# Silu through tanh with two VectorE products, and 1/rms through a power on GpSimd, in a two-layer hybrid decoder step

**Profiler page.** How to read it: one execution, slowest core, us unless ns; L and a number is a source line. 1 busy time by engine, 2 the same in 40 slices (tenths; PEclk the granted TensorE clock), 3 DMA queues, 4 the chain that set the end, 5 groups by cost and what they waited for, 6 DMA issues and landing times.

```text
span 2414.3 us, 42425 instructions; the slowest of 8 cores (2411.5 to 2414.3 us)
## 1 busy us (share of the span) xinstructions
PE 2324.4 (96%) x15519; PEld 1478.1 (61%) x15536; DVE 899.7 (37%) x1810; ACT 628.2 (26%) x1448; POOL 291.0 (12%) x513
## 2 busy tenths in 40 slices
PE   6999999999999997999999999989999999979998
PEld 3555655666666665666656665556666666656665
DVE  3222587522242226222432238762223322362224
ACT  4111154311121114212231114432111211151111
POOL 1001143000100000001000013400000001030000
PEclk9999999999999998999999999999999999989999
DMA  7538432444444442434564534354443544334442
GB/s 166 82 60 139 62 44 42 72 78 75 75 70 80 72 78 45 97 67 77 106 150 68 91 58 72 55 71 71 70 70 54 97 68 72 54 62 80 68 73 75
DMA packets 68408, 184.96 MB, mean 77 GB/s; under 512 B 9616, under 2 KB 18256, under 8 KB 67920
## 3 DMA queue, kind: packets, MB, share of 16 engines
q0 software_dynamic: 53568, 157.34, 40.5%
q1 hardware_dynamic: 14640, 24.90, 3.5%
HBM read 329.58 MB, written 11.99 MB: 141 GB/s over the span
## 4 chain that ended last, share of the span: by engine, by line
PE 85%; DVE 8%; issue 3%; ACT 2%; DMA 1%; DVEq 0%; ACTq 0%; SPq 0%; POOL 0%; POOLq 0%
PE ps_gupair L311 68%; PE ps_bk L311 17%; DVE sb_hT L708 2%; DVE sb_st L807 1%; DVE sb_rp L775 1%; DMA sb_wring<-wgu 1%; DVE sb_xs L882 1%; DMA sb_xs<-xin 0%; DVE sb_reg L833 0%; DVE sb_xs L716 0%; DVEq L281 0%; DVE sb_ovl L757 0%; DVE sb_xs L682 0%; ACT sb_sqr L533 0%; DVE sb_rp L771 0%
## 5 line engine op out<-in xcount | busy, mean ns | idle before, releaser
L311 PE MATMUL ps_gupair<-sb_hT,sb_wring 128*128 128x384 bf16 (+4 forms) x8688 | 1338.9, 317 | 8.7 <-DVE sb_hT L708 4.8
L311 PEld LDWEIGHTS ps_gupair<-sb_hT,sb_wring 128*128 128x128 bf16 x8688 | 852.6, 98 | 490.3 <-issue 21.8
L675 DVE TENSOR_TENSOR sb_ovl<-sb_rp,ps_gupair 128x384 bf16<-128x384 f32 (+4 forms) x528 | 279.2, 529 | 971.6 <-PE ps_gupair L311 967.2
L526 ACT ACTIVATE sb_rp<-ps_gupair 128x384 f32<-128x384 f32 (+4 forms) x528 | 248.2, 470 | 994.3 <-PE ps_gupair L311 994.0
L311 PE MATMUL ps_bk<-sb_ovl,sb_wring 128*128 128x384 bf16 (+4 forms) x2312 | 374.5, 315 | 2.0 <-DVE sb_xs L876 2.0
L311 PE MATMUL ps_gupair<-sb_ovl,sb_wring 128*128 128x384 bf16 (+4 forms) x2312 | 374.4, 315 | 1.1 <-DVE sb_xs L876 0.5
L311 PEld LDWEIGHTS ps_bk<-sb_ovl,sb_wring 128*128 128x128 bf16 x2312 | 226.1, 98 | 127.5 <-issue 3.2
L311 PEld LDWEIGHTS ps_gupair<-sb_ovl,sb_wring 128*128 128x128 bf16 x2312 | 226.1, 98 | 126.3 <-issue 1.7
L910 POOL DMA_DIRECT2D sb_wring<-wgu x176 | 93.6, 533 | 1208.8 <-PE ps_gupair L311 1068.3
L545 ACT ACTIVATE sb_rp<-sb_xs 128x384 f32<-128x384 f32 (+4 forms) x168 | 84.2, 501 | 430.5 <-DVE sb_xs L682 430.3
L708 DVE SCALAR_TENSOR_TENSOR sb_hT<-sb_xs,sb_cst,ps_bk 128x384 bf16<-128x384 f32 (+4 forms) x280 | 148.7, 584 | 28.7 <-ACT ps_bk L555 28.5
(11 more groups left out here) (122 smaller groups left out, 824.3 us busy)
## 6 DMA issues: line engine op xcount, KB each, us to landing
sb_wring<-wgu POOLq DMA_DIRECT2D x176, 512.0 KB, 5.9
sb_wring<-wd POOLq DMA_DIRECT2D x128, 352.0 KB, 5.4
sb_wring<-wmi POOLq DMA_DIRECT2D x46, 256.0 KB, 5.6
sb_wring<-wmo POOLq DMA_DIRECT2D x16, 256.0 KB, 4.5
sb_xs<-xin SPq DMA_DIRECT2D x4, 768.0 KB, 17.7
y_main<-sb_xs SPq DMA_DIRECT2D x8, 384.0 KB, 2.5
sb_xs<-xin SPq DMA_DIRECT2D x4, 400.0 KB, 7.7
sb_xs<-xin SPq DMA_DIRECT2D x1, 1536.0 KB, 6.3
```

Of the source, the lines that this page charges most:

```text
L311: return self.e.matmul(out, lhsT=lhsT, rhs=rhs, start=start, stop=stop)
L526: self.e.activation(out=M.rp[:, sl.i, 0:n], in_=M.bank[ug.i][:, 0:n], func=AF.Silu).then_inc(S.silu.h, S.silu.tick((g.i, f, j, s.idx)))
L675: self.e.tensor_tensor(out=M.aT[:, j, s.c0:s.c1], in0=M.rp[:, sl.i, 0:n], in1=M.bank[uu.i][:, 0:n], op=ALU.mult).then_inc(S.a.h, S.a.tick( ...
```

**Starting point.**

| what | before |
|---|---|
| time, median of 3 runs | 2416.18 us (2416.05 to 2417.04) |
| the profiled execution's own time | 2415.87 us |
| its span (slowest core) | 2414.3 us |
| spans of the 8 cores | 2411.5 to 2414.3 us |
| mean granted clock of TensorE, by die | 0.990 and 0.989 |
| TensorE busy | 2324.4 us (96%) |
| VectorE busy | 899.7 us (37%) |
| ScalarE busy | 628.2 us (26%) |
| GpSimd busy | 291.0 us (12%) |
| ScalarE table loads | 37, mean 1283 ns |

**Reference program.**

```
def rmsnorm(x, g):
    y = x * lax.rsqrt(jnp.mean(x * x, axis=-1, keepdims=True) + RMS_EPS)
    return y * g

def swiglu(x, w_gate, w_up, w_down):
    return (jax.nn.silu(x @ w_gate) * (x @ w_up)) @ w_down

for layer in range(2):
    x = x + 0.5 * swiglu(rmsnorm(x, g[0]), ...)     # D_FF = 2816
    x = x + mix(rmsnorm(x, g[1]))
    x = x + 0.5 * swiglu(rmsnorm(x, g[2]), ...)
return rmsnorm(x, final_gain), ...
```

**Patch.** Tanh and Identity take the places of Silu, Ln and Exp. The gate tile in PSUM is now read again by VectorE, which forms (1 + tanh(g/2)) g and then the product with the up tile; the down rows are added with 0.25 in place of 0.5. The mean square plus epsilon goes to a new SBUF tile, where GpSimd raises it to the power -1/2; the normalising products read it there. The preloads of Ln and Silu are gone, and one of Tanh stands at the start. The weight ring has 14208 elements per partition in place of 17024 (a gate and up tile takes 2048, half a down row 1408), which makes room for the new tile.

```diff
-RB = 17024
+RB = 14208
...
+        self.rs = sb("rs", (4, SW), F32)
+        self.mhalf = sb("mhalf", (1,), F32)
...
+    def R(self, u):
+        return self.rs[:, (5, 6, 7, 1).index(u.i)]
...
 class ScalarE: evac
-        self.e.activation(out=M.rp[:, sl.i, 0:n], in_=M.bank[ug.i][:, 0:n], func=AF.Silu).then_inc(...)
+        self.e.activation(out=M.rp[:, sl.i, 0:n], in_=M.bank[ug.i][:, 0:n], func=AF.Tanh, scale=0.5).then_inc(...)
 class ScalarE: stat
         self.wait_ge(S.sums, n)
-        self.e.activation(out=r, in_=r, func=AF.Ln, bias=EPS, scale=1.0).then_inc(S.ln.h, S.ln.tick(key))
-        self.wait_ge(S.ln, key)
-        self.e.activation(out=r, in_=r, func=AF.Exp, scale=-0.5).then_inc(S.r.h, S.r.tick(key))
+        self.e.activation(out=M.R(u)[:, 0:s.n], in_=M.bank[u.i][:, 0:s.n], func=AF.Identity, bias=EPS, scale=1.0).then_inc(S.ln.h, ...)
 class VectorE: evac
         self.wait_ge(S.silu, (g.i, f, j, s.idx))
         self.wait_ge(S.up, (g.i, f, j, s.idx))
+        self.wait_ge(S.gate, (g.i, f, j, s.idx))
...
-        self.e.tensor_tensor(out=M.aT[:, j, s.c0:s.c1], in0=M.rp[:, sl.i, 0:n], in1=M.bank[uu.i][:, 0:n], op=ALU.mult)
+        t, key = M.rp[:, sl.i, 0:n], (g.i, f, j, s.idx)
+        self.e.scalar_tensor_tensor(out=t, in0=t, scalar=1.0, in1=M.bank[ug.i][:, 0:n], op0=ALU.add, op1=ALU.mult).then_inc(S.a2.h, ...)
+        self.wait_ge(S.a2, key)
+        self.e.tensor_tensor(out=M.aT[:, j, s.c0:s.c1], in0=t, in1=M.bank[uu.i][:, 0:n], op=ALU.mult)
 class VectorE: h, y_out, pool_hist, sample_row
-        in1=M.bank[u.i][:, ...]
+        in1=M.R(u)[:, ...]
+class GpSimd: stat
+        r = M.R(u)[:, 0:s.n]
+        self.wait_ge(S.ln, key)
+        self.wait_ge(S.cset, "dmy")
+        self.e.tensor_tensor(out=r, in0=r, in1=M.mhalf[:, 0:1].broadcast_to([128, s.n]), op=ALU.pow).then_inc(S.r.h, S.r.tick(key))
 class Program: evac
-        ug.rel, uu.rel, sl.rel = (self.S.silu, key), (self.S.a, key), (self.S.a, key)
+        ug.rel, uu.rel, sl.rel = (self.S.a2, key), (self.S.a, key), (self.S.a, key)
 class Program: ffn, rows_out, run
-        self.preload(AF.Ln)
-                        if silu and p is nsubs[1]:
-                            self.preload(AF.Silu)
-        self.preload(AF.Silu)
+        self.preload(AF.Tanh)
```

More of the change, by code:

```diff
@@ L525, in evac @@
         self.wait_ge(S.gate, (g.i, f, j, s.idx))
-        self.e.activation(out=M.rp[:, sl.i, 0:n], in_=M.bank[ug.i][:, 0:n], func=AF.Silu).then_inc(S.silu.h, S.silu.tick((g.i, f, j, s.idx)))
+        self.e.activation(out=M.rp[:, sl.i, 0:n], in_=M.bank[ug.i][:, 0:n], func=AF.Tanh, scale=0.5).then_inc(S.silu.h, S.silu.tick((g.i, f, j, s.idx)))
     def square(self, nm, s, k, sl, n):
@@ L549, in stat @@
         M, S = self.M, self.S
-        key = (nm.g.i, nm.ni, s.idx)
-        r = M.bank[u.i][:, 0:s.n]
         self.wait_ge(S.sums, n)
-        self.e.activation(out=r, in_=r, func=AF.Ln, bias=EPS, scale=1.0).then_inc(S.ln.h, S.ln.tick(key))
-        self.wait_ge(S.ln, key)
-        self.e.activation(out=r, in_=r, func=AF.Exp, scale=-0.5).then_inc(S.r.h, S.r.tick(key))
+        self.e.activation(out=M.R(u)[:, 0:s.n], in_=M.bank[u.i][:, 0:s.n], func=AF.Identity, bias=EPS, scale=1.0).then_inc(S.ln.h, S.ln.tick((nm.g.i, nm.ni, s.idx)))
     def preload(self, func, i):
@@ L653, in begin @@
         self.e.memset(M.onesD[:, :], 1.0 / 1024.0).then_inc(S.cset.h, S.cset.tick("ones"))
+        self.e.memset(M.mhalf[:, :], -0.5).then_inc(S.cset.h, S.cset.tick("mhalf"))
         self.e.memset(M.dmy[:, :], 1.0).then_inc(S.cset.h, S.cset.tick("dmy"))
@@ L674, in evac @@
             self.wait_ge(S.z, (g.i, 2, KC - 1))
-        self.e.tensor_tensor(out=M.aT[:, j, s.c0:s.c1], in0=M.rp[:, sl.i, 0:n], in1=M.bank[uu.i][:, 0:n], op=ALU.mult).then_inc(
-            S.a.h, S.a.tick((g.i, f, j, s.idx)))
+        t, key = M.rp[:, sl.i, 0:n], (g.i, f, j, s.idx)
+        self.e.scalar_tensor_tensor(out=t, in0=t, scalar=1.0, in1=M.bank[ug.i][:, 0:n], op0=ALU.add, op1=ALU.mult).then_inc(S.a2.h, S.a2.tick(key))
+        self.wait_ge(S.a2, key)
+        self.e.tensor_tensor(out=M.aT[:, j, s.c0:s.c1], in0=t, in1=M.bank[uu.i][:, 0:n], op=ALU.mult).then_inc(S.a.h, S.a.tick(key))
     def down_add(self, g, f, m, s, u):
@@ L681, in down_add @@
         self.wait_ge(S.y, (g.i, f, m, s.idx))
-        self.e.scalar_tensor_tensor(out=M.X(s, m), in0=M.bank[u.i][:, 0:n], scalar=0.5, in1=M.X(s, m), op0=ALU.mult, op1=ALU.add).then_inc(
+        self.e.scalar_tensor_tensor(out=M.X(s, m), in0=M.bank[u.i][:, 0:n], scalar=0.25, in1=M.X(s, m), op0=ALU.mult, op1=ALU.add).then_inc(
             S.x.h, S.x.tick((g.i, FNORM[f] + 1, s.idx, m)))
@@ L707, in h @@
                 self.wait_ge(S.pm, (g.i, BLOCKS[g.i][s.idx][-1], hf))
-        self.e.scalar_tensor_tensor(out=M.H(k, s.c0, s.c1), in0=M.X(s, k), scalar=M.cs(C_GAIN + nm.ni * 8 + k), in1=M.bank[u.i][:, 0:s.n],
+        self.e.scalar_tensor_tensor(out=M.H(k, s.c0, s.c1), in0=M.X(s, k), scalar=M.cs(C_GAIN + nm.ni * 8 + k), in1=M.R(u)[:, 0:s.n],
                                     op0=ALU.mult, op1=ALU.mult).then_inc(S.h.h, S.h.tick((g.i, nm.ni, s.idx, k)))
@@ L715, in y_out @@
         self.wait_ge(S.r, (g.i, 6, s.idx))
-        self.e.scalar_tensor_tensor(out=out, in0=M.X(s, k), scalar=M.cs(C_GAIN + 48 + k), in1=M.bank[u.i][:, 0:s.n],
+        self.e.scalar_tensor_tensor(out=out, in0=M.X(s, k), scalar=M.cs(C_GAIN + 48 + k), in1=M.R(u)[:, 0:s.n],
                                     op0=ALU.mult, op1=ALU.mult).then_inc(S.yv.h, S.yv.tick((g.i, s.idx, k)))
@@ L888, in pool_hist @@
         self.wait_x(g, 4, s, k)
-        self.e.scalar_tensor_tensor(out=M.h1c[:, k], in0=M.X(s, k, e - 15, e), scalar=M.cs(C_GAIN + 32 + k), in1=M.bank[u.i][:, c],
+        self.e.scalar_tensor_tensor(out=M.h1c[:, k], in0=M.X(s, k, e - 15, e), scalar=M.cs(C_GAIN + 32 + k), in1=M.R(u)[:, c],
                                     op0=ALU.mult, op1=ALU.mult).then_inc(S.h1c.h, S.h1c.tick(k))
@@ L897, in sample_row, with stat @@
         self.e.scalar_tensor_tensor(out=M.hsx[:, k, 240:304], in0=M.X(s, k, c0, c1), scalar=M.cs(C_GAIN + 32 + k),
-                                    in1=M.bank[u.i][:, c0 - s.c0:c1 - s.c0], op0=ALU.mult, op1=ALU.mult).then_inc(S.hsx.h, S.hsx.tick(k))
+                                    in1=M.R(u)[:, c0 - s.c0:c1 - s.c0], op0=ALU.mult, op1=ALU.mult).then_inc(S.hsx.h, S.hsx.tick(k))
 class GpSimd(Engine):
+    def stat(self, nm, s, u, n):
+        M, S = self.M, self.S
+        key = (nm.g.i, nm.ni, s.idx)
+        r = M.R(u)[:, 0:s.n]
+        self.wait_ge(S.ln, key)
+        self.wait_ge(S.cset, "dmy")
+        self.e.tensor_tensor(out=r, in0=r, in1=M.mhalf[:, 0:1].broadcast_to([128, s.n]), op=ALU.pow).then_inc(S.r.h, S.r.tick(key))
     def weight(self, t, src, off, n, gone, after):
@@ L1880, in __init__ @@
         self.pp, self.hcar = sem("pool_p"), sem("pool_carry")
+        self.a2 = sem("silu_done")
         self.a, self.x, self.h, self.yv, self.part = (sem(n) for n in ("a", "x", "h", "y_out", "squares_summed"))
```

**After the run.** Run time went up by 98.7%.

The kernel became almost twice as slow: the profiled execution took 4800.69 us against 2415.87 us, and the ratio to the kernel before is 1.987, with a 95% interval of 1.982 to 1.992.

A forecast was written before the change was run, and what follows sets the result against it. The prediction took TensorE to bound the kernel, busy 2324 of 2414 us. Exposed statistics at 24 us, products at 3 us and about 6 us back from table loads gave +21 us: 2437 us, range 2413 to 2482.

The forecast's parts named there:

- the price of the power: At each of 42 statistics on GpSimd: 2.5 us estimated; 1.0 to 1.5 us for 384 columns if plain.
- how many statistics lie on the path: At start, end, mixer and pooling: about 12 statistics unhidden, each 2 us more than the Exp, 24 us.
- The second VectorE product: At the gate tiles: 528 added products of about 0.53 us, mostly hidden; 3 us on the first tiles.
- the smaller ring: At the weight ring: it still holds the six tiles that the longest start needs, 0 us.
- The table loads: On ScalarE: 37 removed, 10 directly before a Ln at 1.28 us each; about 6 us back.
- strongest way to the other side: Whole kernel: power like a plain sum, about 1 us, ten table loads before Ln off the starts; 2408 us.
- The direction: Whole kernel: slower with chance 0.65, within 0.2% 0.20, faster 0.15.

**Why the prediction was wrong.**

**The main cause.** Raising 384 columns to the power -1/2 on GpSimd takes 61.5 us; the 42 powers of 256 to 400 columns take 2424 us together, and nearly all of it lies on the path: with a plain product in the power's place, 2371 of the 2385 us that the change had added were gone. With only this part of the change done, the kernel took 4789 us; with only this part undone, 2424 us; with the plain product, on the same engine and tile, 2430 us; with the power on half of the columns, 3614 us.

**The step that failed: the price of the power.** The prediction took GpSimd's plain products and sums (1.03 us for 256 columns, 0.57 us for shorter ones) as the scale, expected 1.0 to 1.5 us for 384 columns if a power were as quick as they are, and put 2.5 us on a statistic by estimate. The power measured 61.5 us for the common width of 384 columns, 25 times the estimate. The plain part of the guess was sound: the product in the same place measured 0.825 us for 384 columns, a little under that. (The scale itself was read loosely: the 1.03 us is a product of one tile with a factor for each partition, and the 0.57 us a mean over sums of 64 to 288 columns.) What failed was the factor between a plain operation and a power, which here is 61.5 / 0.825 = 75; no row of the kernel before had a power on any engine, and the range of 2413 to 2482 us left no room for that ignorance. The Trainium skill, "GPSIMD Engine Reference", section 3.1, gives a measured 4497 ns for a two-input sum (tensor_tensor add) of 2048 fp32 elements, by which an element would take 2.2 ns, an estimate. This trace agrees for sums, at 2.1 ns for each added column; the power's 159 ns is far from both. Whether another exponent, or a power on another engine, costs as much was not tested.

**The second step: how many statistics lie on the path.** The prediction counted about twelve with nothing to hide behind, and let ten more hide behind lost table loads. Whether that holds at a price of 2.5 us was not tested. At the 41 to 64 us that the powers took, nothing hides: VectorE waited for every one of the 42, 2386.6 us in all. A down row of TensorE is 3.7 us, and in the stretch around one power TensorE did two more rows and then stood 38.85 us for a bank. The wait spreads through VectorE's order of work: the normalised rows stand in front of the sums of the down rows, and TensorE waited 697 us for those sums, which do not need the statistic at all. Work that needs nothing of the statistic is held up because it stands behind work that does.

**The second VectorE product: hidden, as forecast.** The prediction put 3 us on 528 more products. They are 279 us of VectorE work, and the kernel with tanh, the products and the small ring but Ln and Exp kept took 2423.65 us, 1.0045 times the kernel before (1.0014 to 1.0076). The interval, 3 to 18 us more than before, holds the product and the smaller ring together: it does not contradict the 3 us forecast for the product and nothing for the ring, and it cannot confirm them one by one.

**The table loads: no gain seen.** The prediction gave back about 6 us for the table loads that go, and its strongest way to the other side, 2408 us, rested on them with a power as quick as a plain sum. The plain product on GpSimd made exactly that condition: 0.825 us, one table load in place of 37, and the kernel took 2429.86 us, 13 us more than before. About 7 of these 13 us are there with Ln and Exp back on ScalarE, and with them the 37 table loads (2423.65 us); the other 6 us came with the way through GpSimd, though it saves 36 loads. At the kernel's end, where the statistic is exposed, that way is longer than a second ScalarE pass: VectorE waited 1.41 us for it, against 1.05 us for Ln and Exp. TensorE's wait for squares, its largest before, went from 39.1 to 45.1 us, so no gain from the loads shows there either. What the loads are worth by themselves was not tested, because every run that dropped most of them also moved the statistic to GpSimd.

**What held.** The direction was forecast as slower, with a chance of 0.65, though for a cost 25 times too small. That TensorE bounds the kernel held as long as the statistic was quick (96% busy with the plain product); with the power TensorE was busy for 50% of the span. The reading that table loads and VectorE's products hardly reach TensorE fits the runs.

**What to carry to other kernels.**

An operation that no trace at hand shows on that engine has an unknown price; do not scale it from sums and products, but time that one instruction at the width in use first, or keep the range wide enough for a factor of tens. Before a step is moved off an engine for the sake of its table loads, see in the waits of the bounding engine whether those loads reach it: here it waited 4.8 us in all for the normalised rows, and 36 of 37 loads taken away together with the step gave no time back. When an in-order engine waits for a slow producer, look at what stands behind the wait: that work is often what the bounding engine really needs.

**What the runs showed of the hardware.**

GpSimd's power costs 159 ns for each column of 128 partitions, between 256 and 384 columns, and the same between 192 and 384 (30.96 us for 192 columns, 61.54 us for 384), so almost nothing of its price is fixed. Its plain product takes 0.825 us for 384.

TensorE also had a lower clock around its waits, as the windows of the kernel after show (stretch, length, busy us and instructions of each engine, granted clock, DMA share, GB/s):

```profile
1080.00:1200.00 120.00, 120.00 (x828) 80.88 (x827) 45.05 (x88) 20.87 (x45) 11.61 (x22) 1.00 0.48 75
1206.00:1250.00 44.00, 6.53 (x41) 3.72 (x38) 0.69 (x2) 0.52 (x1) 43.72 (x1) 0.60 0.00 0
```

In the dense stretch the granted clock was 1.00, the 2.4 GHz level; in the 44 us around one power, with TensorE busy for 6.5 us of them, its mean was 0.60. The first row of 22 matmuls behind that wait took 5.86 us, where a row of the same shape took 3.74 us before it. Over the whole kernel TensorE was busy 79.6 us longer with the same matmuls (of which the trace before lacks 17 of 15536).
